# One entry of the slot table of a weight queue: the late slot `tokens` takes its first load one place later

## The chip, the cores and the metric

The kernel runs on all 8 cores of one Trainium2 chip. Every core reads its inputs from memory, computes, and writes 64 of the 512 output rows. The metric is the device time in microseconds of the slowest core. The kernel before takes 721.68 us (median of 3 runs, 720.66 to 722.17).

## The reference

The block is a decoder layer in float32: a half-step SwiGLU feed-forward, a mixer with two branches (chunked gated linear attention, and sparse attention with an indexer that picks 128 keys per query), a second half-step SwiGLU, a final norm. Cut to what matters here:

```python
h = concatenate([meta, x])                       # 16 + 512 tokens, 1024 features
h = h + 0.5 * swiglu(rmsnorm(h, norm_ffn1), w_gate1, w_up1, w_down1)
u = rmsnorm(h, norm_mix)
z = split_in(u @ w_in)                           # 13 projections
y_a = gla_mixer(...); y_b = dsa_mixer(...)
merged = sigmoid(ga) * (y_a @ w_up_a) + sigmoid(gb) * (y_b @ w_up_b)
h = h + merged @ w_out
h = h + 0.5 * swiglu(rmsnorm(h, norm_ffn2), w_gate2, w_up2, w_down2)
out = rmsnorm(h, norm_final)[16:]                # 512 rows
```

The second feed-forward has 2816 hidden features: gate and up weights of 1024 x 2816 each, a down weight of 2816 x 1024.

## The kernel before

**Two halves.** Up to about 470 us every core computes the first feed-forward and the shared keys for all 528 tokens, with weights that it streams through three small buffers (`raw`). After that it works on its own 64 tokens alone: projections, attention, output projection, second feed-forward. TensorE takes these weights as its moving side, from a second stream of 40 loads, `LOADS`, in the order in which TensorE uses them.

**The queue of loads.** A load is a slab of 128 partitions x 4096 floats (2048 KB; the loads of the third chunk of the feed-forward are 1536 KB, the last load `fd5` is 1024 KB). SyncE issues them one after the other, in list order, at L378 (the helper `own`). Ahead of each it waits until the place where the slab goes is free. The wait holds SyncE, so every load behind it in the list waits too. All loads leave through one DMA queue and are moved in the order of issue.

**The places.** There are five ring slots and five late slots (`LATE`), which lie in memory that other tensors occupy until late in the kernel. A late slot has an entry in the table: the number of the load that takes it first. `late_free` says what that load waits for. For the slot `tokens` it is `zt_mm` at 24, the last of the weighted sums (L1006 and L1010) that read the token-major copy of u, `utok`, which lies there. Once a late slot has been taken it is a slot like the others. Every load that the table does not name takes the slot whose last load is the earliest of all that hold one (`BEFORE` and `SLOT`), and waits until TensorE has used that load up, counted by `ring_used`.

**The last load.** `fd5` goes to the slot `values`. In the list it is last, but SyncE issues it early: just ahead of the load that the table gives to `tokens` (the test `LOAD[name] == LATE["tokens"]` in the loop).

**Names.** Around the change the list reads: `dv0`, `dv1` (values of the sparse attention, L1059), `ub0`, `ub1` (L1096), `wo0`, `wo1` (L1121, L1137 and others of that stage), `f0g0`, `f0g1` (gate weights of feed-forward chunk 0, two halves of the contraction), `f0u0`, `f0u1` (up weights of chunk 0), `f1g0` to `f2u1` (the chunks 1 and 2, L774), `fd0` to `fd5` (down weights, L1180). Before the change `f0u0` goes to `tokens`, `f0u1` to ring slot 1 (which `dv0` held), `f2u1` to `tokens` again and `fd0` to ring slot 1 again.

Of the kernel before, what the change touches and what calls it, by code (L numbers as in the profile page):

```python
# [83 lines left out]
for _n in PARTS:  # L84
    for _ft in range(_f, _f + _n):
# [19 lines left out]
LOAD = {name: s for s, name in enumerate(LOADS)}  # L105
# [1 line left out]
PIECES = 4  # L107
EARLY_EVERY, EARLY_FROM = 2, 8

LATE = {"gla": LOAD["dv1"], "bias": LOAD["ub0"], "rows": LOAD["ub1"], "tokens": LOAD["f0u0"],  # L110
        "values": LOAD["fd5"]}

SLOT, BEFORE = [], []
for _s in range(len(LOADS)):
    _late = [n for n, first in LATE.items() if first == _s]
    if _late:
# [17 lines left out]
def build(nc, io):  # L134
    ctx = ExitStack()
    with ctx:
        def sem(name):
            return ctx.enter_context(nc.semaphore(name))
# [194 lines left out]
        raw_in = [sem(f"raw_in{n}") for n in range(RAW)]  # L333
        ring_in = {n: sem(f"ring_in_{n}") for n in [*range(RING), *LATE]}

# [20 lines left out]
        def _(sp):  # L356
# [13 lines left out]
            def own(name, cut=slice(None)):  # L370
                n, cols = LOAD[name], load_cols(name)
                if BEFORE[n] in late_free:
                    sp.wait_ge(*late_free[BEFORE[n]])
                elif BEFORE[n] is not None:
                    sp.wait_ge(*ring_free(LOADS[BEFORE[n]]))
                if name == LOADS[RING - 1]:
                    sp.wait_ge(s["lvl_cast"], 1)
                sp.dma_start(ring_at(name)[:, 0:cols][:, cut], io["w_own"][n][:, 0:cols][:, cut])\  # L378
                  .then_inc(ring_in[SLOT[n]], 16)
# [21 lines left out]
            for name in LOADS[EARLY:-1]:  # L401
                if LOAD[name] == LATE["tokens"]:
                    own(LOADS[-1])
# [1182 lines left out]
```

## Time and profile before

| | |
|---|---|
| median of 3 runs | 721.68 us |
| profiled execution, its own time | 722.6 us |
| its span, slowest core (core 5) | 720.8 us |
| spans of the 8 cores | 709.4 to 720.8 us |
| PE busy | 684.5 us (95%) |
| DVE, ACT, POOL busy | 282.9, 207.6, 201.1 us |
| bytes moved by DMA | 123.44 MB, mean 171 GB/s |

The span is the time from the first to the last instruction of a core; the time of the execution is 1.8 us longer. The page cuts the span in 40 slices of 18.02 us. In its line of DMA shares the slices stand from 0 to 9 (9 is 90% or more of the time of the 16 DMA engines), and from slice 30 on they read 3 7 9 6 5 9 9 9 9 3. Times in the rows below are microseconds from the start of the core's span, and the core is core 5 unless another is named.

### The profile page before, as it was taken

Reading aid. Unit: us, or ns where it says so; the run is one execution under the profiler, and the core shown is the slowest. Engines: PE = TensorE matmul, PEld = TensorE weight load, DVE = VectorE, ACT = ScalarE, POOL = GpSimd, SP = SyncE. Lnnn points to the kernel's source line nnn. Section 1 sums busy time; section 2 is a strip of 40 time slices with the busy share of each in tenths; the row PEclk is TensorE's granted clock in tenths of the full one; section 3 lists DMA queues with packets and bytes.
Section 4 is the critical chain, followed back from the end, with each engine's and each line's share of the span. In section 5 each row is a group of like instructions: output and inputs, shape, how many; then the busy total and the mean of one; then the engine's idle time right before and its main releaser. Section 6 shows DMA issues by size and latency. Waiting matters only on the chain. (4 is left out here: it accounts for less than half of the span.)

```text
span 720.8 us, 11384 instructions; the slowest of 8 cores (709.4 to 720.8 us)
## 1 busy us (share of the span) xinstructions
PE 684.5 (95%) x5027; PEld 583.8 (81%) x5027; DVE 282.9 (39%) x345; ACT 207.6 (29%) x322; POOL 201.1 (28%) x140
## 2 busy tenths in 40 slices
PE   6799999999999999999999989989999999999776
PEld 5799999999999999999999987725667768753343
DVE  3873353354335423542463955492432000011101
ACT  5332322222222222222222732118634221111010
POOL 2433533532454345424532632100170000000000
PEclk7899999999999999999999999999999999999989
DMA  8134934843552143214321323366963796599993
GB/s 249 59 107 111 258 102 112 258 142 104 164 173 60 45 131 118 60 48 129 117 61 57 119 90 144 117 241 227 332 258 102 278 355 257 195 318 313 347 352 140
DMA packets 24505, 123.44 MB, mean 171 GB/s; under 512 B 2864, under 2 KB 5680, under 8 KB 19976
## 3 DMA queue, kind: packets, MB, share of 16 engines
q1 hardware_dynamic: 23344, 121.14, 51.6%
q10 hardware_dynamic: 1112, 1.57, 0.7%
q8 instruction: 40, 0.66, 0.4%
q14 instruction: 9, 0.07, 0.0%
HBM read 122.42 MB, written 0.28 MB: 170 GB/s over the span
## 5 line engine op out<-in xcount | busy, mean ns | idle before, releaser
L416 POOL TENSOR_TENSOR wl<-raw,wh 128x1024 fp32r<-128x1024 f32 (+2 forms) x96 | 175.3, 1829 | 261.9 <-ACT wh L474 261.8
L752 PE MATMUL pb<-xh,wh 128*128 128x264 f32 x784 | 164.1, 291 | 9.6 <-DVE xl L1200 8.1
L752 PE MATMUL pb<-xl,wh 128*128 128x264 f32 x784 | 162.2, 288 | 0.0
L752 PE MATMUL pb<-xh,wl 128*128 128x264 f32 x784 | 161.8, 288 | 0.0
L474 ACT ACTIVATE wh<-raw 128x1024 fp32r<-128x1024 f32 (+2 forms) x97 | 80.6, 831 | 262.1 <-PE pb L752 235.5
L752 PEld LDWEIGHTS pb<-xh,wh 128*128 128x128 f32 x784 | 124.4, 192 | 12.6 <-issue 6.7
L752 PEld LDWEIGHTS pb<-xl,wh 128*128 128x128 f32 x784 | 124.0, 192 | 0.0
L752 PEld LDWEIGHTS pb<-xh,wl 128*128 128x128 f32 x784 | 123.7, 192 | 0.0
L752 PE MATMUL pb<-ah,wh 128*128 128x264 f32 x352 | 71.8, 285 | 0.0
L752 PE MATMUL pb<-ah,wl 128*128 128x264 f32 x352 | 71.6, 285 | 0.0
L752 PE MATMUL pb<-al,wh 128*128 128x264 f32 x352 | 71.6, 285 | 0.0
L1261 DVE SCALAR_TENSOR_TENSOR hT<-pb,hT 128x528 f32<-128x528 f32 x48 | 33.6, 706 | 71.7 <-PE pb L752 71.7
L752 PEld LDWEIGHTS pb<-ah,wh 128*128 128x128 f32 x352 | 54.8, 188 | 0.1
L752 PEld LDWEIGHTS pb<-al,wh 128*128 128x128 f32 x352 | 54.6, 188 | 0.0
L752 PEld LDWEIGHTS pb<-ah,wl 128*128 128x128 f32 x352 | 54.5, 188 | 0.0
L1240 DVE TENSOR_TENSOR g<-zg,sg 128x528 f32<-128x528 f32 x22 | 43.8, 1993 | 19.4 <-ACT sg L524 19.4
L1010 PE MATMUL pb<-pT,utok 128*128 128x256 f32 x192 | 44.7, 379 | 0.0
L1249 DVE TENSOR_TENSOR al<-actf,ah 128x528 fp32r<-128x528 f32 x22 | 35.7, 1621 | 19.3 <-ACT ah L528 19.3
L1222 DVE TENSOR_TENSOR zg<-pb,rstd 128x528 f32<-128x528 f32 x22 | 15.6, 707 | 61.0 <-PE pb L752 61.0
L1010 PEld LDWEIGHTS pb<-pT,utok 128*128 128x128 f32 x192 | 34.8, 190 | 4.3
L774 PE MATMUL pb<-ring,u 128*64 128x512 f32 (+1 forms) x176 | 34.2, 540 | 2.4 <-DMA ring<-in_w_own 2.4
L991 PE MATMUL pb<-u,qkT 128*128 128x264 f32 x128 | 29.6, 388 | 0.0
(251 smaller groups left out, 617.4 us busy)
## 6 DMA issues: line engine op xcount, KB each, us to landing
ring<-in_w_own SPq DMA_DIRECT2D x20, 2048.0 KB, 12.6
raw<-in_w_up SPq DMA_DIRECT2D x44, 512.0 KB, 4.3
ring<-in_w_own SPq DMA_DIRECT2D x20, 512.0 KB, 5.2
raw<-in_w_down SPq DMA_DIRECT2D x32, 256.0 KB, 2.7
late_gla<-in_w_own SPq DMA_DIRECT2D x3, 2048.0 KB, 20.0
late_bias<-in_w_own SPq DMA_DIRECT2D x3, 2048.0 KB, 19.1
late_rows<-in_w_own SPq DMA_DIRECT2D x3, 2048.0 KB, 24.7
ring<-in_w_own SPq DMA_DIRECT2D x3, 1536.0 KB, 28.3
```

Of the source, the lines that this page charges most:

```text
L416: pool.tensor_tensor(wl[:, g % SPLIT, 0:cols], raw[:, g % RAW, 0:cols], f(wh[:, g % SPLIT, 0:cols]), ALU.subtract).then_inc(s["w_lo"], 1)
L474: act.activation(wh[:, g % SPLIT, 0:cols], raw[:, g % RAW, 0:cols], ACT.Copy).then_inc(s["w_hi"], 1)
L752: mm = pe.matmul(pb[:, b + i, 0:HALF], w, x[:, k, i * HALF:(i + 1) * HALF], start=k == 0 and n == 0, stop=k == kts - 1 and n == 2)
L774: mm = pe.matmul(pb[g * OWN:(g + 1) * OWN, bank, 0:n], x(k0 + k), ring_at(name)[:, c:c + n], start=k0 + k == 0, stop=k0 + k == KT - 1)
L991: mm = pe.matmul(pb[:, 2 * (t % 2) + i, 0:HALF], qkT[:, k, t * P:(t + 1) * P], u[:, k, i * HALF:(i + 1) * HALF], start=k == 0, stop=k == K ...
L1010: mm = pe.matmul(out(pb[:, bank, 0:PART]), utok[0:n, c - 1, m * P:(m + 1) * P], rows(pT[0:n, c - 1, :]), start=False, stop=c == len(CHUNKS ...
L1222: dve.tensor_tensor(two(dst), wide(PAIR[g]), two(rstd[:, :]), ALU.mult).then_inc(s["evac"], 1)
L1240: dve.tensor_tensor(g2[:, :], zg[:, :], sg[:, :], ALU.mult).then_inc(s["gated"], 1)
L1249: dve.tensor_tensor(al[:, k, :], actf[:, :], f(ah[:, k, :]), ALU.subtract).then_inc(s["act_lo"], 1)
L1261: dve.scalar_tensor_tensor(out=two(hT[:, m, :]), in0=wide(PAIR[g]), scalar=0.5, in1=two(hT[:, m, :]), op0=ALU.mult, op1=ALU.add).then_inc( ...
```

## The change

The entry of `tokens` names `f0u1` where it named `f0u0`:

```diff
-LATE = {"gla": LOAD["dv1"], "bias": LOAD["ub0"], "rows": LOAD["ub1"], "tokens": LOAD["f0u0"],
+LATE = {"gla": LOAD["dv1"], "bias": LOAD["ub0"], "rows": LOAD["ub1"], "tokens": LOAD["f0u1"],
```

The rest follows from the rule for slots. `f0u0` and later `f2u1` go to ring slot 1, `f0u1` and later `fd0` to `tokens`. `fd5` moves one place back as well.

SyncE, the stretch from `wo0` on, before. `ring` is a ring slot, `late_...` a late slot. The four loads of the first row are `wo0`, `wo1`, `f0g0`, `f0g1`; the second row is `fd5`, the third `f0u0`, the fourth `f0u1`:

```order
L378 DMA ring<-in_w_own 128x4096 [waits ring_used] x4
L378 DMA late_values<-in_w_own 128x2048 [waits ring_used]
L378 DMA late_tokens<-in_w_own 128x4096 [waits zt_mm]
L378 DMA ring<-in_w_own 128x4096 [waits ring_used]
L378 DMA late_gla<-in_w_own 128x4096 [waits ring_used]
L378 DMA late_bias<-in_w_own 128x4096 [waits ring_used]
L378 DMA late_rows<-in_w_own 128x4096 [waits ring_used]
```

The same stretch of SyncE, changed; the fifth load of the first row is `f0u0`:

```order
L378 DMA ring<-in_w_own 128x4096 [waits ring_used] x5
L378 DMA late_values<-in_w_own 128x2048 [waits ring_used]
L378 DMA late_tokens<-in_w_own 128x4096 [waits zt_mm]
L378 DMA late_gla<-in_w_own 128x4096 [waits ring_used]
L378 DMA late_bias<-in_w_own 128x4096 [waits ring_used]
L378 DMA late_rows<-in_w_own 128x4096 [waits ring_used]
```

`f0u0` now stands ahead of `fd5` and waits for `ring_used` (the use of `dv0`) where it waited for `zt_mm`. That wait has passed to `f0u1`.

TensorE, where chunk 0 of the feed-forward is multiplied (the difference; `x2T` is its input, `late_gla` holds `f1g0`):

```order
 L1137 MATMUL pb<-ring,x2T 64x512 x16
 L1161 MATMUL pb<-mean,h2s 64x1 x16
+L774 MATMUL pb<-ring,x2T 64x512 x8
 L774 MATMUL pb<-late_tokens,x2T 64x512 x8
-L774 MATMUL pb<-ring,x2T 64x512 x8
 L774 MATMUL pb<-late_gla,x2T 64x512 x8
```

Its instructions, their sizes and their order stay; only the places that two of them read from are exchanged.

## Rows read from the trace of the kernel before

**Rows 1.** Spans and granted clock by core; core: us, mean granted TensorE clock.

```profile
core 4: 710.2 us, clock 0.982
core 5: 720.8 us, clock 0.981
```

**Rows 2.** Chain that ended last, its end; start us, us, who.

```profile
669.42 40.69 DMA ring<-in_w_own
...
710.15 5.42 PE pb L1180 x48
```

**Rows 3.** Timeline of SyncE's queue; start us, us, issuing instruction.

```profile
594.08 0.43 SPq L378 DMA_DIRECT2D late_values<-in_w_own  x1
618.30 0.33 SPq L378 DMA_DIRECT2D late_tokens<-in_w_own  x1
618.68 0.43 SPq L378 DMA_DIRECT2D ring<-in_w_own  x1
621.96 0.33 SPq L378 DMA_DIRECT2D late_gla<-in_w_own  x1
630.46 0.33 SPq L378 DMA_DIRECT2D late_bias<-in_w_own  x1
...
669.42 0.33 SPq L378 DMA_DIRECT2D ring<-in_w_own  x1
```

**Rows 4.** Stretches: length, busy us by engine, PE clock, DMA share, GB/s.

```profile
594.00:604.00 10.00, 10.00 (x87) 8.88 (x88) 0.41 (x1) 1.54 (x4) 0.00 (x0) 1.00 1.00 359
604.00:608.00 4.00, 4.00 (x34) 3.48 (x31) 0.00 (x0) 0.66 (x2) 0.00 (x0) 1.00 0.77 324
...
612.00:620.00 8.00, 8.00 (x64) 6.99 (x64) 0.00 (x0) 1.81 (x5) 0.00 (x0) 1.00 0.01 2
620.00:632.00 12.00, 11.52 (x120) 7.62 (x116) 1.69 (x4) 1.15 (x3) 0.00 (x0) 1.00 1.00 324
...
690.00:708.00 18.00, 14.28 (x115) 8.73 (x113) 0.00 (x0) 1.98 (x3) 0.00 (x0) 0.92 0.98 374
...
620.00:708.00 88.00, 76.99 (x547) 38.53 (x545) 8.46 (x17) 9.50 (x17) 0.00 (x0) 0.96 0.99 336
```

**Rows 5.** Timeline of TensorE, 600 to 620 us.

```profile
601.19 3.71 PE L1059 MATMUL pb<-ring,zT 128*64 128x128 f32 x64
...
616.38 1.89 PE L1010 MATMUL pb<-pT,utok 128*128 128x256 f32 x8
```

**Rows 6.** Waits of TensorE, 560 to 722 us; total us, times, longest.

```profile
PE pb L1180 <- DMA ring<-in_w_own: 4.9, 2, 3.7
PE pb L1180 <- DMA late_bias<-in_w_own: 2.5, 1, 2.5
PE pb L774 <- DMA late_tokens<-in_w_own: 2.4, 1, 2.4
PE pb L1180 <- DMA late_rows<-in_w_own: 1.2, 1, 1.2
PE pb L774 <- DMA ring<-in_w_own: 0.7, 1, 0.7
```

**Rows 7.** Timeline of TensorE from 640 us, in brackets the idle time before.

```profile
647.84 3.63 PE L774 MATMUL pb<-late_tokens,x2T 128*64 128x512 f32 x16
...
674.47 0.66 PE L766 MATMUL pb<-ident,fa 128*128 128x128 f32 x4
675.84 2.80 PE L774 MATMUL pb<-ring,x2T 128*64 128x384 f32 x16 [0.72 <-DMA ring<-in_w_own]
...
687.53 6.27 PE L1180 MATMUL pb<-ring,actT 128*64 128x256 f32 x32 [3.71 <-DMA ring<-in_w_own]
```

**Rows 8.** Core 4, two stretches, columns as in the group of stretches.

```profile
616.00:620.00 4.00, 4.00 (x40) 2.67 (x38) 0.85 (x2) 0.00 (x0) 0.00 (x0) 1.00 1.00 426
...
624.00:630.00 6.00, 6.00 (x52) 3.53 (x50) 0.36 (x1) 0.77 (x2) 0.00 (x0) 1.00 1.01 336
```

**Rows 9.** The tile late_values: time from its one issue to landing.

```profile
DMA to landing us min/median/max: 14.5/14.5/14.5
```

## The prediction, written before the changed kernel ran

> **What bounds the kernel now.** I read the spans first: the slowest core is core 5, with 720.8 us; its neighbour core 4 takes 710.2 us [rows 1]. The time of this execution is 722.6 us, so 1.8 us lie around the span, and it stands 0.9 us above the median of the runs shown, 721.68.
>
> Second, the chain that ended last. PE is busy for 95% of the whole, but the end of the chain is not its work: a load is issued at 669.42 and lands 40.69 us later, at 710.11, and PE starts on it at 710.15 [rows 2]. It is `fd4`, the last load that SyncE issues [rows 3]. A load of 2048 KB does not take 40 us by itself, so it stood behind others.
>
> Third, the stretches. From 620 to 708 us the DMA engines are busy for 0.99 of the time at 336 GB/s; between 612 and 620 us they do nothing (0.01); between 604 and 608 us their share is 0.77, and the bytes moved from 594 to 608 (359 x 10 + 324 x 4 = 4.9 MB) are the last of what had been issued before [rows 4]. So the reader is to see three things: a full stream, then about 12 us of rest, then a full stream that lasts to the end. What is moved after 620 us is everything from `f0u0` to `fd4`: eleven loads of 2048 KB (`f0u0`, `f0u1`, four of chunk 1, `fd0` to `fd4`) and the four of chunk 2 at 1536 KB. That is 28,672 KB, or 29.4 million bytes (MB below), and 29.4 MB / 336 GB/s = 87.4 us against the 88 that the stretch has.
>
> Fourth, why the rest. SyncE issues `fd5` at 594.08 and nothing more until 618.30, where `f0u0` goes out [rows 3]. PE starts its last weighted sum at 616.38 and ends it at 616.38 + 1.89 = 618.27, and `f0u0` was waiting for just that [rows 5]. `f0u1` follows 0.38 us later, because its own condition had long been true: `dv0` was used up at 601.19 + 3.71 = 604.90 [rows 5].
>
> **The change part by part.** No instruction is added or removed, and PE does the same matmuls from other places. I cost these at nothing. Four issues change their place or their wait.
>
> `f0u0` takes the slot of `dv0`, so it can leave at 604.90 instead of 618.30: 13.4 us earlier. `f0u0` is used by PE at 647.84, with no wait before it [rows 7], so its own earlier landing brings nothing. What brings something is the order of bytes: the transfer falls into the rest. From issue to first bytes I take 1.7 us (618.30 to the start of the full stretch at 620) [rows 3, 4]; so it starts at 606.6.
>
> `fd5` loses its early place: it is now held behind `f0u0` and leaves at about 605.3 instead of 594.08. Nothing else is held by it. It landed 14.5 us after its issue [rows 9]; even so late as behind `f0u0` it has to move, together with it, 2.1 + 1.05 = 3.15 MB from 606.6 on. At 336 GB/s that is 9.4 us, at the 426 GB/s of rows 8 it is 7.4 us: done between 614 and 616. Its first reader comes after `fd4`, past 710. Cost nothing, with 94 us of cover. What was in front of it loses 1.05 MB of company before 608 and is done some 3 us sooner; nobody waits for that.
>
> `f0u1` now carries the wait for `zt_mm` and leaves at 618.30 instead of 618.68. It is needed at 651.3, the start of `f0u0`'s matmuls, 647.84, plus their 3.6 us [rows 7]. With an empty queue in front it lands near 620 + 6.2 + 2, at 628. Nothing.
>
> The issues behind it (621.96, 630.46 and so on to 669.42) wait for uses by PE, and PE waits for no load ahead of 669.42: the first of its waits for one in the last part is the 0.72 us before 675.84 [rows 7]. So these issues keep their times. `f2u1` waits for the use of `f0u0`, `fd0` for that of `f0u1`, as before.
>
> The sum: after 620 us there is one load of 2.10 MB less to move in an unbroken stream. At the 336 GB/s of the whole stretch that is 2.10 / 336 GB/s = 6.2 us; at its slowest part shown, 324, it is 6.5; at its fastest, 374, it is 5.6 [rows 4]. `fd4` lands at 710.1 - 6.2 = 703.9.
>
> Does PE follow? Its waits for loads after 669 sum to 4.9 + 2.5 + 2.4 + 1.2 + 0.7 = 11.7 us [rows 6]; this is the most that any speeding up of this stream can give before PE is the bound. 6.2 is below it. After the last landing the same 10.7 us of work follow (710.1 to 720.8). 722.6 - 6.2 = 716.4 for a run like the profiled one, and from the median 721.7 - 6.2 = 715.5.
>
> Does the stream stay unbroken? With `f0u0` gone, at 630.46 only `f0u1` and `f1g0` (4.2 MB) stand ahead of `f1g1`. From 620 at 324 GB/s they last 12.9 us, to 632.9; `f1g1` is ready to move at 630.46 + 1.7 = 632.2. They meet, just. Later ones have more in front of them: `f1u0` leaves with `f1g1` (PE counts `ub0` and `ub1` as used together), which makes 12.5 us of work at once, and from 647.84 on each 3.6 us in which PE uses up a load [rows 7] free a place for one that takes 6.2 us to move.
>
> **A page against the trace.** Core 4 reads 426 GB/s from 616 to 620 us and 336 from 624 to 630, with its DMA engines busy for all of both stretches [rows 8]; so the same queue has two speeds, and I take it that a neighbour decides which. The Trainium skill (HBM Reference, the section Specifications (TRN2)) has two cores share one memory domain, with about 425 GB/s for a core that streams alone and about 358 when both do. By it a byte that is moved earlier is worth what the neighbour leaves at that time, and the estimate from that page's figures for 2.10 MB is 5.9 us shared and 4.9 us alone. That the shared figure is 336 and not 358 is what the trace shows.
>
> **The rivals.**
>
> *Half the gain.* If the load that goes is worth the fast speed, because this core drains its last loads while its neighbour has already finished (374 GB/s on average over 690 to 708 [rows 4]), and if it moves its first two loads at 426 GB/s, too. Then 4.2 MB last 9.9 us, from 620 to 629.9, and the stream stops until 632.2: 2.3 us lost. The removed load is worth 2.10 / 426 = 4.9 us, less 2.3 gives 2.6 us: 719.1. Against it: the slowest core is the one whose neighbour is ahead and streaming (324 in 620 to 632), and where the two loads do run faster, the later ones are that much nearer their end. For it: core 4 does run at 426 at the start of its stream. A value between, with the fast speed and no stop, is 4.9 us: 716.8.
>
> *More than the load.* If both first loads run fast and the rest at 336: the stream restarts at 632.2 with 29.4 - 6.3 = 23.1 MB, and ends 68.7 us later, at 700.9, where it ended at about 708. That is 7.1 us, or 714.6; with the rest at 340 another 0.8: 713.8. This is the lower end.
>
> *Nothing.* The wait of `f0u0` goes but the bytes come no sooner: the rest from 608 to 620 would have to be not idle in the memory itself, with the neighbour filling it. Then 721.7. The neighbour is ahead by some us and rests in nearly the same stretch, and two cores at once still reach 2 x 336 against 426 alone, so even beside a streaming neighbour a load in the rest is moved at a cost to the neighbour, not to this core. Only a stream with another bound than bytes makes it nothing.
>
> *Slower: the half clock at the end.* The first of the down products takes 6.27 us for 32 matmul rows, where the tail's 48 rows take 5.42 [rows 2, 7]; the granted clock is 0.92 on average over 690 to 708 [rows 4]. So some of this stretch runs at 1.2 GHz and not 2.4, and before the 6.27 the engine had waited 3.71 us. If the new rhythm of waits held the clock down from 675.1 to the end, PE would be the bound: its two up products of chunk 2 take 2.80 x 6.27 / 3.6 = 4.9 each, five down products 6.27 each, `fd5` half of one: 675.1 + 9.8 + 31.4 + 3.1 + 0.6 for the transposes = 720.0 where the chain has 715.6. That is 4.4 us slower: 726.1. It decides only if nearly all of the stretch is slow; with the down products alone slow it is 680.7 + 31.4 + 3.7 = 715.8, no change. Against it: PE waits less after the change (11.7 - 6.2 = 5.5 us), and it is after waits that the long product stands.
>
> **How the numbers follow.** My forecast, a load's worth at the speed of the stream, 715.5, with its own range 714.2 to 717.0: 0.74. More than the load, 713.5 to 714.2: 0.08. Half the gain, 717 to 719.5: 0.11. Nothing: 0.05. Slower: 0.02. The range from 713.9 to 718.2 leaves out some 0.15. About 0.2% (1.4 us) is what a measurement of this kernel can tell from no change; faster by more than that is 0.92, within it 0.06, slower 0.02.
>
> **What would show it.** In the changed profile of the slowest core: `f0u0` issued at about 605, `fd5` 0.4 us behind it, `f0u1` at about 618; a DMA share near 1 from 606.6 to about 615, then a rest of 4 to 6 us, then an unbroken 0.99 from 620 to about 702; the issues from 622 to 669 at their old times; `fd4` landing 34 to 35 us after its issue, not 40.7; PE's waits for loads near 5.5 us in sum. The forecast is wrong if the DMA share falls near 631 us for more than a microsecond, if the rate after 620 drops below 336 and takes the load's worth back, if PE waits for `f0u1` or `fd5`, or if down products of 6 us fill the end.

## The result and the profile after

The changed kernel takes 715.48 us (median of 5 runs, 714.13 to 717.7) beside 722.17 us for the kernel before in the same session (5 runs, 720.66 to 722.52). The ratio is 0.9917, with a 95% interval of 0.9894 to 0.994: faster by 6.0 us at the ratio. A repetition beside other kernels gave 714.63 us and 0.9915 (0.990 to 0.993). The prediction said 715.5. In many executions of these sessions one of the two dies (cores 0 to 3, or 4 to 7) ran at a lower granted clock and took longer, whatever the kernel, so all times and differences here are taken from undisturbed dies alone.

The slowest core of the profiled execution (717.7 us) is core 2, with a span of 715.9 us. All rows of this section are of the changed kernel, from core 2 where no other is named. First SyncE's queue (start us, us, issue), which answers to [rows 3]:

```profile
589.78 15.00 SPq L378 DMA_DIRECT2D ring<-in_w_own  x3
604.82 0.43 SPq L378 DMA_DIRECT2D late_values<-in_w_own  x1
617.81 0.33 SPq L378 DMA_DIRECT2D late_tokens<-in_w_own  x1
621.46 0.33 SPq L378 DMA_DIRECT2D late_gla<-in_w_own  x1
629.96 0.33 SPq L378 DMA_DIRECT2D late_bias<-in_w_own  x1
...
668.92 0.33 SPq L378 DMA_DIRECT2D ring<-in_w_own  x1
```

`f0u0` is the third load of the first row, issued at 604.45; `fd5` stands behind it, `f0u1` leaves at 617.81. From there on the times of issue have not moved against the kernel before, beyond the 0.5 us by which this core is ahead of the one shown there.

The stretches (length, busy us by engine, PE clock, DMA share, GB/s), which answer to [rows 4]:

```profile
594.00:604.00 10.00, 10.00 (x93) 8.96 (x93) 0.00 (x0) 1.54 (x4) 0.00 (x0) 1.00 0.99 359
604.00:606.00 2.00, 2.00 (x16) 1.67 (x13) 0.00 (x0) 0.00 (x0) 0.00 (x0) 1.00 0.68 254
606.00:614.00 8.00, 8.00 (x42) 7.06 (x41) 0.00 (x0) 1.92 (x6) 0.00 (x0) 1.00 0.95 348
...
615.00:619.00 4.00, 4.00 (x38) 3.40 (x38) 0.00 (x0) 1.04 (x3) 0.00 (x0) 1.00 0.03 8
...
620.00:630.00 10.00, 9.52 (x99) 6.30 (x96) 0.88 (x3) 1.15 (x3) 0.00 (x0) 1.00 0.95 357
630.00:634.00 4.00, 4.00 (x38) 2.44 (x36) 0.81 (x2) 0.38 (x1) 0.00 (x0) 1.00 0.86 258
...
620.00:702.00 82.00, 76.59 (x534) 38.10 (x531) 8.45 (x17) 9.49 (x17) 0.00 (x0) 0.95 0.98 332
```

Where the kernel before rested for 12 us, the engines now move `f0u0` and `fd5` (606 to 615), and 4 us of rest are left. The stream after 620 us ends at 702 and not at 708, at nearly the same rate, 332 GB/s. Between 630 and 634 it thins to a share of 0.86: this is the place where `f1g1` waits for `ub0`.

On a core that streams faster at first, that place is a hole, worth (1 - 0.48) x 3 = 1.6 us. Core 7, same columns:

```profile
612.00:623.00 11.00, 10.52 (x123) 7.72 (x124) 0.85 (x2) 1.81 (x5) 0.00 (x0) 1.00 0.91 343
623.00:626.00 3.00, 3.00 (x29) 1.79 (x26) 0.85 (x2) 0.00 (x0) 0.00 (x0) 1.00 0.48 164
626.00:640.00 14.00, 14.00 (x102) 7.35 (x102) 2.36 (x6) 1.78 (x4) 0.00 (x0) 1.00 1.00 336
```

Last TensorE's end (start us, us, what, in brackets the idle time before it), which answers to [rows 7] and [rows 2]:

```profile
681.25 3.67 PE L1180 MATMUL pb<-late_tokens,actT 128*64 128x256 f32 x32 [1.31 <-DMA late_tokens<-in_w_own]
...
687.17 5.74 PE L1180 MATMUL pb<-late_gla,actT 128*64 128x256 f32 x32 [1.77 <-DMA late_gla<-in_w_own]
693.80 4.43 PE L1180 MATMUL pb<-late_bias,actT 128*64 128x256 f32 x32 [0.88 <-DMA late_bias<-in_w_own]
699.19 4.43 PE L1180 MATMUL pb<-late_rows,actT 128*64 128x256 f32 x32 [0.97 <-DMA late_rows<-in_w_own]
704.06 4.43 PE L1180 MATMUL pb<-ring,actT 128*64 128x256 f32 x32 [0.43 <-DMA ring<-in_w_own]
```

`fd4` was issued at 668.92 and landed at 704.01, after 35.1 us and not 40.7. PE's waits for loads sum to 1.31 + 1.77 + 0.88 + 0.97 + 0.43 = 5.4 us, where they were 11.7. Each product but the first is slow here: 5.74 us for the second and 4.43 for the next three, against 3.67. The granted clock from 690 to 702 us is 0.77 on this core (1.00 is 2.4 GHz). Such products are not of the change's making: cores 6 and 7 have them in the kernel before, cores 2 and 3 in the changed one. What follows the last landing is 715.9 - 704.0 = 11.9 us, where it was 10.7.

### The profile page after: what moved, and what is told of

It is laid out like the page before. It is cut to its first block and busy times, and to the rows that moved or that the text cites. A ratio compares the mean times of both kernels' runs of the same rounds, so it can differ in the third digit from the quotient of the medians.

```text
span 715.9 us, 11384 instructions; the slowest of 8 cores (705.0 to 715.9 us)
## 1 busy us (share of the span) xinstructions
PE 687.1 (96%) x5027; PEld 585.2 (82%) x5027; DVE 283.5 (40%) x345; ACT 207.5 (29%) x322; POOL 201.2 (28%) x140
## 5 line engine op out<-in xcount | busy, mean ns | idle before, releaser
L752 PEld LDWEIGHTS pb<-xh,wh 128*128 128x128 f32 x784 | 124.5, 192 | 11.9 <-issue 5.9
L1240 DVE TENSOR_TENSOR g<-zg,sg 128x528 f32<-128x528 f32 x22 | 42.1, 1916 | 19.6 <-ACT sg L524 19.6
```

The costliest lines, as they stand in the source:

```text
L752: mm = pe.matmul(pb[:, b + i, 0:HALF], w, x[:, k, i * HALF:(i + 1) * HALF], start=k == 0 and n == 0, stop=k == kts - 1 and n == 2)
L1240: dve.tensor_tensor(g2[:, :], zg[:, :], sg[:, :], ALU.mult).then_inc(s["gated"], 1)
```

## The experiments

Spans of single cores differ by 8 us or more from one execution to the next. So beside the ratio, where enough executions were left for one, the table has a second measure: of each die that counts the span of its slowest core, and the mean of these, with its standard error. The kernel before is taken from the same session as each experiment. The difference of the changed kernel, -6.0, comes from the last of three sessions, together with the last two rows. Where an experiment of another session is compared with it, the comparison is uncertain by 0.5 us (one standard error).

| kernel | dies | slowest core of a die, us | before, same session | difference |
|---|---|---|---|---|
| changed kernel, again | 8 | 712.7 ± 0.2 | 718.7 ± 0.2 | -6.0 |
| fd5 early | 10 | 714.0 ± 0.4 | 719.8 ± 0.2 | -5.8 |
| places alone | 18 | 719.5 ± 0.2 | 719.8 ± 0.2 | -0.3 |
| f0u0 held to the sixth sum | 8 | 715.1 ± 0.3 | 719.8 ± 0.2 | -4.7 |
| one place further | 17 | 720.3 ± 0.2 | 719.8 ± 0.2 | +0.5 |
| fd0 to fd4 half loaded | 9 | 703.7 ± 0.3 | 718.6 ± 0.3 | -14.9 |
| fd5's products between fd1 and fd2 | 8 | 711.1 ± 0.3 | 718.6 ± 0.3 | -7.5 |
| f0u1 in pieces | 10 | 712.1 ± 0.3 | 718.6 ± 0.3 | -6.5 |
| fd5 moved, fd4 in halves | 7 | 710.8 ± 0.3 | 718.6 ± 0.3 | -7.8 |
| all three | 7 | 709.8 ± 0.2 | 718.7 ± 0.2 | -8.9 |
| all three, fd1 to fd4 in halves | 7 | 708.7 ± 0.3 | 718.7 ± 0.2 | -10.0 |

My theory: the end of the kernel is the end of an unbroken stream of bytes, and the change takes one load of 2.10 MB out of it by moving it into a rest of the queue. Rivals: the places themselves, the later `fd5`, or late slots being better taken late.

**fd5 early.** The change, but `fd5` is issued ahead of `f0u0` again.

```diff
-                if LOAD[name] == LATE["tokens"]:
+                if name == "f0u0":
                     own(LOADS[-1])
```

> The changed kernel, but fd5 is issued ahead of f0u0 again, at about 594 us as before the change; only f0u0's own wait and slot are new. Theory (what counts is how many bytes are left in the stream that runs unbroken from 620 us to the end): fd5 was moved before 620 us in either order, so the time is that of the changed kernel, 6.2 us below before, about 715.5 to 716; the DMA share is near 1 up to about 613, with no hole at 605. Rival (the later fd5 helps, since it leaves the memory to the neighbour's loads between 597 and 605): 1 to 3 us slower than the changed kernel.

Measured: -5.8 us, against -6.0 for the changed kernel. The queue of its core 3 and two stretches of it:

```profile
591.55 0.51 SPq L378 DMA_DIRECT2D late_values<-in_w_own  x1
602.41 0.33 SPq L378 DMA_DIRECT2D ring<-in_w_own  x1
615.77 0.33 SPq L378 DMA_DIRECT2D late_tokens<-in_w_own  x1
...
604.00:612.00 8.00, 8.00 (x42) 7.06 (x42) 0.00 (x0) 1.96 (x6) 0.00 (x0) 1.00 0.99 394
612.00:616.00 4.00, 4.00 (x25) 3.30 (x25) 0.00 (x0) 0.85 (x3) 0.00 (x0) 1.00 0.00 0
```

The hole at 605 is gone. The rest begins at 612 and not at 615, of which 2 us are only that this core is ahead of the one shown above (its `f0u1` leaves at 615.77, there at 617.81). The time does not change by more than the measurement's 0.5 us. The place of `fd5` in the queue is worth nothing, as long as it is moved before the stream starts; the rival's 1 to 3 us are excluded but for its lower end.

**Places alone.** The same, and `f0u0` waits for `zt_mm` at 24 too, so that it leaves when it left before.

```diff
+                if name == "f0u0":
+                    sp.wait_ge(s["zt_mm"], 24)
```

> fd5 at its old place, and f0u0 in ring slot 1, f0u1 in tokens, f2u1 and fd0 exchanged as in the changed kernel, but f0u0 also waits for the last weighted sum (zt_mm at 24), so that it is issued at 618.3 us as before. It has the change's places without its earlier transfer. Theory (bytes): as before, 721.7 to 722.2, ratio 1.000. Rival (the places themselves are the gain): 715.5, ratio 0.991.

Measured: ratio 0.9991 (0.9965 to 1.0017), and -0.3 us. On core 1 `f0u0` leaves at 617.55, and `fd4` needs 41.79 us to land. So the exchange of slots is worth nothing, and the whole gain hangs on the 13.4 us by which `f0u0` leaves sooner.

**Held to the sixth sum.** As the last with 22 for 24.

> As the last, but f0u0 waits for zt_mm at 22, the sixth sum of the second half, which PE ends at about 614.4 us on the slowest core's clock before. Theory: the stream starts 618.30 - 614.35 = 3.95 us earlier and has no other change, so the gain is 4.0 us (ratio 0.9945); with the 6.2 us cap not reached. Rival (gain is all or nothing, set by whether f0u0 is in the stream with its followers): 0 or 6.2 us.

Measured: -4.7 us, with some 0.4 us of uncertainty. On core 3 `f0u0` leaves at 612.86, 3.86 us ahead of `f0u1`, and `fd4` lands 35.61 us after its issue. The gain is neither nothing nor all: it grows with the time by which the stream starts sooner (nothing at 0 us, 4.7 at 3.9, 6.0 at 13.4, where the load is through before the others start). It is 0.7 us above my 4.0, about two standard errors, and I leave open whether this is more than chance.

**One place further.** The table names `f1g0` for `tokens`.

```diff
-LATE = {"gla": LOAD["dv1"], "bias": LOAD["ub0"], "rows": LOAD["ub1"], "tokens": LOAD["f0u1"],
+LATE = {"gla": LOAD["dv1"], "bias": LOAD["ub0"], "rows": LOAD["ub1"], "tokens": LOAD["f1g0"],
```

> The table entry one place further still: tokens takes f1g0 first. f0u0 goes to ring slot 1 at 604.9 us, f0u1 to the place of dv1 (free at 621.96), then fd5, then f1g0. Theory: the stream starts at 622 + 1.7 = 623.7 instead of 620.0 (3.7 us lost), holds fd5 (1.05 MB, 3.1 us more) and no longer f0u0 (6.2 us less): 0.6 us slower than before, ratio 1.001. Rival (what helps is that late slots are taken later): faster than the changed kernel, under 715.

Measured: ratio 1.0001 (0.998 to 1.0023), and +0.5 us. The queue of core 3 and three of its stretches:

```profile
588.47 15.00 SPq L378 DMA_DIRECT2D ring<-in_w_own  x3
620.14 0.33 SPq L378 DMA_DIRECT2D late_gla<-in_w_own  x1
620.52 0.43 SPq L378 DMA_DIRECT2D late_values<-in_w_own  x1
620.99 0.43 SPq L378 DMA_DIRECT2D late_tokens<-in_w_own  x1
...
612.00:616.00 4.00, 4.00 (x22) 3.53 (x21) 0.00 (x0) 0.77 (x2) 0.00 (x0) 1.00 0.00 0
616.00:620.00 4.00, 4.00 (x67) 3.53 (x65) 0.00 (x0) 0.66 (x2) 0.00 (x0) 1.00 0.00 0
620.00:630.00 10.00, 9.51 (x86) 5.97 (x84) 1.69 (x4) 1.16 (x3) 0.00 (x0) 1.00 0.79 260
```

`f0u0` is early here as well, and its 6.2 us are gained; but the stream starts 3.7 us later, since its first load now waits for `dv1`, and it carries `fd5` besides (3.1 us). The three terms add up to 0.6 us, and 0.5 is measured. That late slots should be taken late is no rule.

**Half the down loads.** `fd0` to `fd4` load only the first half of their columns; TensorE multiplies by what else lies in the slots, so the output is another one, and the stream is 5.24 MB shorter.

```diff
                 n, cols = LOAD[name], load_cols(name)
+                if name in ("fd0", "fd1", "fd2", "fd3", "fd4"):
+                    cols //= 2
```

> The changed kernel, with only the first half of the columns of fd0 to fd4 loaded (TensorE multiplies by what else lies in the slots; that part of the computation is wrong and only the time counts). The stream is 5.24 MB shorter, 15.6 us at 336 GB/s. Theory: PE becomes the bound, since all its waits for loads (11.7 us in before's slowest core, 5.5 us left by the change) are gone, so the time is 722.2 - 11.7 = 710.5 us, ratio 0.984; the issues up to 669 us stay. Rival (the end is bound by bytes alone): 715.5 - 15.6 = 700 us.

Measured: -14.9 us (three executions take 706.05, 706.3 and 706.48 us). Neither number fits: it is not the bytes' 22 us, nor the 11.7 us at which I had put the bound of PE. TensorE on core 1 of this kernel:

```profile
679.23 3.62 PE L1182 MATMUL pb<-late_tokens,actT 128*64 128x256 f32 x32
...
683.26 3.67 PE L1182 MATMUL pb<-late_gla,actT 128*64 128x256 f32 x32
686.76 3.62 PE L1182 MATMUL pb<-late_bias,actT 128*64 128x256 f32 x32
690.21 3.62 PE L1182 MATMUL pb<-late_rows,actT 128*64 128x256 f32 x32
693.67 3.62 PE L1182 MATMUL pb<-ring,actT 128*64 128x256 f32 x32
```

PE waits for no load, so it is the bound, as the theory has it. But the waits that went took something with them. From the transposes of chunk 1 to the last reduction PE needs 699.22 - 673.43 = 25.8 us here, and 715.75 - 674.47 = 41.3 in the kernel before ([rows 7]; the 715.75 is the start of that reduction in its timeline). Of the 15.5 us between them 11.7 are waits and 2.6 are the product of `fd0`, which took 6.27 us after a wait of 3.71 and takes 3.62 without one. The rest, 1.1 us, is between neighbouring products: where none waits, one is recorded to start 0.17 us before the other ends (690.21 against 686.76 + 3.62).

The long product of the kernel before has its own reason in the trace, the granted clock. Core 5 of it, in [rows 4]'s columns (`fd0`'s product runs from 687.53 to 693.80):

```profile
684.00:686.00 2.00, 0.00 (x0) 0.00 (x0) 0.55 (x1) 0.00 (x0) 0.00 (x0) 1.00 1.02 328
...
688.00:690.00 2.00, 2.00 (x12) 1.33 (x10) 0.00 (x0) 0.00 (x0) 0.00 (x0) 0.50 1.00 336
690.00:692.00 2.00, 2.00 (x12) 1.25 (x10) 0.00 (x0) 0.00 (x0) 0.00 (x0) 0.50 0.98 328
```

TensorE had waited from 683.8 to 687.5, and then it multiplied at 0.50, which is 1.2 GHz. On core 1 of this experiment the granted clock is 1.00 from 679 to 699 us.

**fd5's products between fd1 and fd2.** TensorE's order of the down products; the loads stay.

```diff
-            for i in range(6):
+            for i in (0, 1, 5, 2, 3, 4):
...
-                                           ring_at(name)[:, o:o + PART], start=k == 0, stop=k == FT - 1)
-                    if i == 5 and c == 0:
+                                           ring_at(name)[:, o:o + PART], start=k == 0, stop=k == 19)
+                    if i == 4 and c == 0:
```

> The changed kernel, with the products of fd5 (in memory since about 615 us) done between those of fd1 and fd2 and not last. Loads are untouched. Theory: its 1.9 us now fall into PE's waits for fd2 to fd4 (5.5 us in sum after the change), and only fd4's 3.67 us follow the last landing: 1.9 us below the changed kernel, 713.6, ratio to before 0.988. Rival (PE's waits are not waits for bytes but follow PE's own work): no gain against the changed kernel, 715.5.

Measured: -7.5 us, 1.5 below the changed kernel, where 1.9 was expected and the uncertainty is about 0.5. Core 0:

```profile
687.06 1.90 PE L1180 MATMUL pb<-late_values,actT 128*64 128x256 f32 x16
690.43 3.67 PE L1180 MATMUL pb<-late_bias,actT 128*64 128x256 f32 x32 [1.47 <-DMA late_bias<-in_w_own]
695.94 3.67 PE L1180 MATMUL pb<-late_rows,actT 128*64 128x256 f32 x32 [1.84 <-DMA late_rows<-in_w_own]
700.79 3.67 PE L1180 MATMUL pb<-ring,actT 128*64 128x256 f32 x32 [1.17 <-DMA ring<-in_w_own]
```

After `fd5` PE still waits 1.47, 1.84 and 1.17 us: the work went into waits that exist after the change too. The end is still set by bytes.

**f0u1 in pieces.** The load of `f0u1` is cut in three by columns, each piece as soon as the weighted sums no longer read that part of `utok`.

```diff
+                if name == "f0u1":
+                    for m0, m1 in ((0, 4), (4, 6), (6, 8)):
+                        sp.wait_ge(s["zt_mm"], 2 * KT + m1)
+                        sp.dma_start(ring_at(name)[:, :].rearrange("p (c m) -> p c m", c=4)[:, :, m0 * P:m1 * P],
+                                     io["w_own"][n].rearrange("p (c m) -> p c m", c=4)[:, :, m0 * P:m1 * P])\
+                          .then_inc(ring_in[SLOT[n]], 16)
+                    return
```

> The changed kernel, with the load of f0u1 into the place of utok cut in three by columns: the first half goes after the fourth of the last eight weighted sums (about 611 us), a quarter after the sixth (614) and a quarter after the eighth (618.3). It fills the rest of 4 to 6 us that the change leaves before 620. Theory: 1.6 MB more are moved before 620, but f1g1 and f1u0 can only leave at 630.5 when ub0 and ub1 are used up, so the stream runs dry before 632 and starts again there with 23.1 MB whatever came before: 0 to 1.1 us below the changed kernel, about 715, ratio to before 0.991; a visible hole in the DMA share between 622 and 632. Rival (every byte moved before 620 counts in full, as it did for f0u0): 1.6 MB / 336 GB/s = 4.7 us below the changed kernel, 710.8.

Measured: -6.5 us, 0.5 below the changed kernel, which is within the theory's 0 to 1.1 and, at an uncertainty of 0.5, not told from nothing. Core 5:

```profile
606.00:620.00 14.00, 14.00 (x115) 12.49 (x115) 0.00 (x0) 2.60 (x8) 0.00 (x0) 1.00 0.99 319
620.00:628.00 8.00, 7.51 (x70) 4.59 (x68) 0.84 (x2) 1.15 (x3) 0.00 (x0) 1.00 0.90 325
628.00:631.00 3.00, 3.00 (x28) 1.80 (x26) 0.84 (x2) 0.09 (x1) 0.00 (x0) 1.00 0.40 82
631.00:690.00 59.00, 55.63 (x367) 25.35 (x364) 6.75 (x13) 8.25 (x14) 0.00 (x0) 1.00 0.99 333
```

The rest before 620 us is filled (0.99), and it comes back as a hole from 628 to 631 (0.40). From 631 on the stream moves at its usual rate (333 GB/s). The rival's 4.7 us are excluded: a byte moved early is worth its time only while the stream behind it has no other hole.

**fd4 in halves.** fd5 moved as above; `fd4` is two transfers with a semaphore each, and PE works on the first half when it is there.

```diff
+                if name == "fd4":
+                    sp.dma_start(ring_at(name)[:, 0:cols // 2], io["w_own"][n][:, 0:cols // 2]).then_inc(s["fd4_in"], 16)
+                    cut = slice(cols // 2, cols)
...
+                if i == 4:
+                    pe.wait_ge(s["fd4_in"], 16)
```

> The kernel with fd5's products between fd1 and fd2, and the last load fd4 in two halves with a semaphore each; PE multiplies by the first half while the second is under way. Theory: half of fd4's 3.67 us comes off what follows the last landing, 1.8 us below the kernel with fd5 moved alone, 3.7 us below the changed kernel: 711.8, ratio to before 0.9855. Rival (PE is by now the bound, since its waits are used up): no more than the kernel with fd5 moved, 713.6.

Measured: -7.8 us, only 0.3 below the kernel with `fd5` moved alone (uncertainty 0.5). Core 1:

```profile
696.96 5.30 PE L1191 MATMUL pb<-late_rows,actT 128*64 128x256 f32 x32 [2.45 <-DMA late_rows<-in_w_own]
702.09 1.89 PE L1181 MATMUL pb<-ring,actT 128*64 128x256 f32 x16
703.82 1.89 PE L1191 MATMUL pb<-ring,actT 128*64 128x256 f32 x16
```

PE waits for neither half: when it is through with `fd3`, `fd4` has landed whole. My 1.8 us was wrong on its face. With `fd4` whole, PE waited only 1.17 us for it (core 0 above), and halves can't give more than that wait. Here it was less still, since `fd3`'s product took 5.30 us after a wait of 2.45, with a granted clock of 0.50 from 697 to 699 us. So the measured 0.3 does not exclude the rival's gain of nothing. Its reason does not hold, since PE's waits are not used up: it still waits for `fd3`.

**The changed kernel again**, to stand beside the last two.

> The changed kernel once more, beside the two that follow, to have all three on one chip. Theory and rival alike: 715.5 (714.1 to 717.7), ratio to before 0.991.

Measured: 714.63 us, ratio 0.9915 (0.990 to 0.993), and -6.0 us.

**All three.** Pieces, `fd5` moved, `fd4` in halves.

> f0u1 in three pieces, fd5's products between fd1 and fd2, fd4 in halves, all at once. Measured singly on the cores of an undisturbed die, in the mean of the slower core: the changed kernel 713.2, pieces 712.1, fd5 moved 711.1, fd5 moved and fd4 halved 710.8. Theory (they act on different things: bytes before 632, PE's rest, the end after the last landing): 1.1 + 2.4 = 3.5 us below the changed kernel, 712.0, ratio to before 0.986. Rival (PE is the bound once fd5 and fd4 are moved, so that an earlier stream brings nothing): 713.0.

Measured: 712.41 us, ratio 0.9883 (0.9863 to 0.9902), and -8.9 us; 2.9 below the changed kernel of the same session, with an uncertainty of 0.3. The theory had 3.5, the rival 2.5, so this run does not decide between them.

**fd1 to fd4 in halves.** As the last, all four loads in halves, and `fd5` between `fd2` and `fd3`.

> As the last, with fd1 to fd4 all in halves and fd5's products between fd2 and fd3. Theory (what took fd4's half away was a wait of 1.7 to 2.5 us for fd3, and a product of fd3 that took 5.3 and not 3.67 us): PE works each half as it lands, waits in shorter pieces, and about 1.9 us of fd4 remain after the last landing: 1 to 2 us below the last kernel, 710.5. Rival (the slow product comes by itself at this place): the same as the last.

Measured: ratio 0.9867 (0.9847 to 0.9888), executions of 710.09, 711.22 and 712.56 us, and -10.0 us: 4.0 below the changed kernel and 1.1 below the last one (uncertainty 0.4), as the theory had it. Core 3:

```profile
687.13 1.95 PE L1196 MATMUL pb<-late_bias,actT 128*64 128x256 f32 x16 [1.18 <-DMA late_bias<-in_w_own]
690.28 1.95 PE L1206 MATMUL pb<-late_bias,actT 128*64 128x256 f32 x16 [1.21 <-DMA late_bias<-in_w_own]
...
696.05 1.95 PE L1206 MATMUL pb<-late_rows,actT 128*64 128x256 f32 x16 [0.37 <-DMA late_rows<-in_w_own]
698.53 1.95 PE L1196 MATMUL pb<-ring,actT 128*64 128x256 f32 x16 [0.54 <-DMA ring<-in_w_own]
700.98 1.95 PE L1206 MATMUL pb<-ring,actT 128*64 128x256 f32 x16 [0.50 <-DMA ring<-in_w_own]
```

The waits are short (1.21 us at most), no product is slow, on this core or the seven others, and what follows the last landing begins with 1.95 us of products. This is the fastest of the kernels that compute the whole output, about 4 us below the changed one (3.5 by the ratios). That the shorter waits keep the products fast fits the rows, but finer loads came with them, so the two are not told apart.

## Why the prediction was right, and where it was not

**The bound.** The end was taken to be a stream of bytes, from the chain's last load, its 40.7 us to landing, and the 0.99 of DMA share. The runs bear it out from both sides: a load less in the stream is 6.0 us, a start 3.7 us later with 1.05 MB more is those 6 us given back, and 5.24 MB less makes PE the bound.

**The sum.** 2.10 MB at 336 GB/s, 6.2 us, against 6.0 measured in the repetition, and 40.7 - 35.1 = 5.6 us in the time to landing of the slowest cores of the two profiled executions. `f0u0` left at 604.45, `fd5` behind it, `f0u1` at 617.8, the later issues at their old times, all as written. The zeros hold too: the slots (-0.3 us), `fd5` (0.2 us of difference). That the median came out at 715.48 and the forecast at 715.5 is luck in the last digits: the five runs spread from 714.13 to 717.7, and the kernel before stood at 722.17 when the two were run together, not at the 721.68 that I had started from.

**The meeting at 632 us.** I had `f1g1` just meet the end of `f1g0` on the slowest core. It thins there to 0.86 for 4 us, which is 0.6 us lost. From 620 to 702 the rate was 332 GB/s, below the 336 that I had named as a sign against me; it did not take the load's worth back. On the early cores the stop is real (1.6 us on core 7), as the rival of half the gain had it for a core that streams fast at first. There `fd4` landed 37.7 to 37.9 us after its issue before the change (cores 3, 4 and 6) and 33.5 to 34.1 after it (cores 0, 3, 4 and 7), about 4 us sooner and not 6. Those cores don't set the time.

**The other rivals.** Against 6.0 us with a standard error of 0.3 stand 2.6 and 4.9 us (half the gain), 7.1 (more than the load) and 0 (nothing). None of them fits. A product at the half clock stands near the end in both kernels (core 5 before, core 2 after), but in neither does it fill the end, as the slower rival needed.

**The neighbour.** The rule of the Trainium skill (HBM Reference, Specifications (TRN2)), that a core alone streams faster than two of a pair, fits [rows 8], and its shared figure stays above every long stretch of the changed kernel (332 GB/s from 620 to 702 us). By the estimate from its figure for a core alone the load was worth 4.9 us, by the shared one 5.9. The measured 6.0 lies with the shared price, and with my 336 GB/s.

**What failed: the bound of PE.** I wrote that the 11.7 us of PE's waits is the most that speeding up the stream can give. It is not: taking bytes away gave 14.9 us. The term that was mis-sized is PE's own work between the waits, which I had taken as fixed. On the two cores compared, 2.6 us of it was one product that ran at a granted clock of 0.50 behind a wait, and 1.1 us the overlap of neighbouring products. The prediction had that slow product in its rival of the half clock, but left it out of the bound. It did not touch the forecast, since 6.2 us lay below either bound. Nor was the work after the last landing a constant: 10.7 us before, 11.9 us in the changed profile, where the products of the slowest core took 4.43 us each at a granted clock of 0.77. Within one execution this hides 1.2 us of the gain: 722.6 to 717.7 is 4.9 us, and the medians show more.

## What to carry to other kernels

Where an in-order queue of loads ends the kernel, look for its last rest before the stream that never stops, and ask which load behind the rest could leave sooner; here it was worth its bytes at the stream's own rate, though its own reader did not need it sooner. Then look for the next hole behind it, since it takes back whatever is moved beyond it. A place in the queue is cheap for a load that is needed last, as long as it is still moved before the stream starts, and a wait for a place that comes free late holds back everything in the list behind it, so such places should go to the load that would wait about as long anyway: one entry further cost all of the gain.

## What the runs showed of the hardware

Products of the same size and operands (32 records) took 3.62 to 3.67 us in most places. On the eight cores of the two profiled executions, before and after, 19 of them took 5.0 to 6.5 us, and each of these stands right behind a wait of 1.8 to 3.9 us for a load. Where the granted clock was read beside such a product, it had fallen to 0.50, which is 1.2 GHz: in the kernel before for the 6.27 us after a wait of 3.71, in the kernel with `fd4` in halves for the 5.30 after 2.45. A third speed, 4.43 us, stands in stretches whose granted clock reads 0.81 (on core 2 of the changed kernel from 693 to 702 us); there the waits before it were under 1 us.

A wait of this length does not always bring the slow product. Core 5 of the changed kernel worked at 3.67, with a granted clock of 1.00, after a wait of 3.07:

```profile
691.06 3.67 PE L1180 MATMUL pb<-late_bias,actT 128*64 128x256 f32 x32 [3.07 <-DMA late_bias<-in_w_own]
```

So the rows show that idle time of TensorE costs more than itself in places, here 2.6 us on top of 11.7. I had priced such waits at their own length. What decides in which of these places the clock falls was not tested.
